# The first norm of x ahead of the splits of the first weights, and the constants fetched later, in a two-layer hybrid network

### What does this kernel compute?

```python
def rmsnorm(x, g):
    xf = x.astype(jnp.float32)
    y = xf * lax.rsqrt(jnp.mean(xf * xf, axis=-1, keepdims=True) + EPS)
    return (y * g.astype(jnp.float32)).astype(x.dtype)

def reference(...):
    cos, sin = rope_tables(x.shape[1], DA_DIM)
    for l in range(DEPTH):
        x = x + hybrid_mixer(rmsnorm(x, norm_mix[l]), w_in[l], ...)   # three kinds of attention
        x = x + memory_cross_attention(rmsnorm(x, norm_x[l]), rmsnorm(mem, norm_mem[l]), ...)
        h = rmsnorm(x, norm_ffn[l])
        x = x + (swiglu(h, ...) if l % 2 == 0 else moe_swiglu(h, ...))
    return rmsnorm(x, norm_final)
```

### What was edited?

In the first layer ScalarE splits only half 0 ahead of the norm's high halves, and halves 1 to 3 behind them. VectorE scales x without a split in between; it splits half 0 behind the scaling, then takes the norm's low halves, then splits halves 1 to 3. The second part of the constants is asked for at the step gd_q#1, behind the split of half 5, instead of right behind x. The fetch of the next gain row moves behind the splits of halves 1 to 3. The second layer is as it was.

```diff
@@ norm_high (ScalarE)
                     act.wait_ge(sem("norm_transposed"), 2 * i + j + 1)
                     copy(dst[:, j * 1024:(j + 1) * 1024], pb(4 + 2 * j, 2)).then_inc(sem("norm_hi"), 1)
+                if i == 0:
+                    for h in range(1, AHEAD):
+                        split(h)
@@ the loop over the steps (ScalarE)
                         if layer == 0:
-                            act.wait_ge(sem("x_in"), 16)
-                            act.dma_start(const[:, N_FIRST:], t["const"][:, N_FIRST:]).then_inc(sem("const_in"), 16)
                             norm_squares(layer, s)
-                        for h in range(AHEAD):
+                        for h in range(AHEAD if layer else 1):
                             split(4 * len(CHUNKS) * layer + h)
                     u, _, end = half_of(layer, s) if "#" in s else ("", 0, False)
                     for h in halves_ahead(layer, s):
                         split(h)
+                    if s == "gd_q#1" and layer == 0:
+                        act.dma_start(const[:, N_FIRST:], t["const"][:, N_FIRST:]).then_inc(sem("const_in"), 16)
@@ norm and norm_low (VectorE)
             def norm(layer, s):
-                if s == "norm_mix" and layer == 0:
-                    norm_scale(layer, s, lambda: split(0)).then_inc(sem("xn_ready"), 1)
-                    for h in range(1, AHEAD):
-                        split(h)
-                else:
-                    norm_scale(layer, s).then_inc(sem("xn_ready"), 1)
+                norm_scale(layer, s).then_inc(sem("xn_ready"), 1)

             def norm_low(layer, s):
                 i = 4 * layer + NORM_NO[s]
+                if i == 0:
+                    split(0)
...
                     low(where, slice(j * 1024, (j + 1) * 1024), pb(4 + 2 * j, 2)).then_inc(sem("norm_out"), 1)
+                if i == 0:
+                    for h in range(1, AHEAD):
+                        split(h)
```

### Where does the old version spend its time?

The page is one execution under the profiler, slowest core; times in us unless marked ns, Lnnn a source line. Parts: engine busy times, 40 slices in busy tenths (PEclk is TensorE's granted clock), DMA queues, the critical chain, the costliest instruction groups (busy, mean ns, idle before and its releaser), DMA issues.

```text
span 2100.9 us, 27373 instructions
## 1 busy us (share of the span) xinstructions
PE 1934.0 (92%) x10666; PEld 1677.1 (80%) x10666; DVE 1497.9 (71%) x1187; ACT 1212.6 (58%) x1052; POOL 35.9 (2%) x36
## 2 busy tenths in 40 slices
PE   6997998979996997998969999999999999999994
PEld 5887998858886896998957888888888888888883
DVE  4856557635543866557638888888888888888884
ACT  3553344534333544334527777777777777777773
POOL 1000000000000000000000000000000000000000
PEclk9999999989998999999989999999999999999997
DMA  6765334556633453334539999999999999999992
GB/s 209 252 239 181 121 99 136 168 170 204 195 102 120 147 154 111 104 107 131 181 130 349 391 361 394 356 391 371 374 391 353 394 353 395 363 381 386 361 390 109
DMA packets 239794, 531.57 MB, mean 253 GB/s; under 512 B 10388, under 2 KB 33144, under 8 KB 239592
## 3 DMA queue, kind: packets, MB, share of 16 engines
q1 hardware_dynamic: 232352, 502.83, 67.6%
q10 hardware_dynamic: 5944, 23.13, 3.0%
q0 software_dynamic: 1424, 4.56, 0.7%
HBM read 507.94 MB, written 22.54 MB: 253 GB/s over the span
## 4 chain that ended last, share of the span: by engine, by line
PE 79%; DVE 9%; issue 5%; ACT 5%; DMA 2%; POOL 0%; SPq 0%; DVEq 0%; POOLq 0%; ACTq 0%
PE psum L483 23%; PE psum L485 23%; PE psum L484 23%; PE psum L476 6%; PE psum L479 3%; DVE work_r L1369 3%; DVE work L1369 2%; ACT work_r L998 2%; ACT work L995 2%; DMA work<-in_w_in_dram 1%; DVE work L1441 1%; DVE work L1391 0%; DVE work L1754 0%; DVE s16b L1717 0%; ACT work L998 0%
## 5 line engine op out<-in xcount | busy, mean ns | idle before, releaser
L1369 DVE TENSOR_TENSOR work_r<-work,work_r 128x2048 fp32r<-128x2048 f32 (+1 forms) x569 | 1081.0, 1915 | 345.5 <-ACT work_r L998 344.3
L998 ACT ACTIVATE work_r<-work 128x2048 fp32r<-128x2048 f32 (+1 forms) x573 | 917.6, 1610 | 349.5 <-PE psum L485 299.4
L483 PE MATMUL psum<-work_r,work_r 128*128 128x512 f32 (+1 forms) x2920 | 1054.0, 361 | 32.5 <-DVE work_r L1369 18.2
L485 PE MATMUL psum<-work_r,work_r 128*128 128x512 f32 (+1 forms) x2920 | 1036.6, 355 | 0.0
L484 PE MATMUL psum<-work_r,work_r 128*128 128x512 f32 (+1 forms) x2920 | 1036.6, 355 | 0.0
L483 PEld LDWEIGHTS psum<-work_r,work_r 128*128 128x128 f32 x2920 | 559.9, 192 | 115.6 <-issue 20.6
L485 PEld LDWEIGHTS psum<-work_r,work_r 128*128 128x128 f32 x2920 | 559.1, 191 | 77.0
L484 PEld LDWEIGHTS psum<-work_r,work_r 128*128 128x128 f32 x2920 | 560.2, 192 | 71.6
L479 PE MATMUL psum<-const,work 128*128 128x128 f32 x714 | 106.3, 293 | 83.1 <-DVE work L1391 41.6
L479 PEld LDWEIGHTS psum<-const,work 128*128 128x128 f32 x714 | 91.2, 151 | 99.5 <-DVE work L1369 37.1
L998 ACT ACTIVATE work<-psum 128x1024 f32<-128x1024 f32 (+2 forms) x70 | 64.5, 934 | 139.3 <-PE psum L479 52.8
(11 more groups left out here) (129 smaller groups left out, 465.2 us busy)
## 6 DMA issues: line engine op xcount, KB each, us to landing
work<-in_w_gate_exp_dram SPq DMA_DIRECT2D x112, 1024.0 KB, 7.4
work<-in_w_up_exp_dram SPq DMA_DIRECT2D x112, 1024.0 KB, 8.0
work<-in_w_down_exp_dram SPq DMA_DIRECT2D x112, 1024.0 KB, 7.0
work<-in_w_in_dram SPq DMA_DIRECT2D x128, 512.0 KB, 4.1
work<-in_w_gate_dense_dram SPq DMA_DIRECT2D x22, 512.0 KB, 3.9
work<-in_w_up_dense_dram SPq DMA_DIRECT2D x22, 512.0 KB, 4.9
work<-in_w_down_dense_dram SPq DMA_DIRECT2D x11, 1024.0 KB, 5.0
token_rows<-work ACTq DMA_DIRECT2D x3, 3072.0 KB, 12.3
```

Source lines behind the costliest of these rows:

```text
L483: nc.tensor.matmul(o, a[0], b[0], start=first, stop=False, skip_group_check=not check)
L485: return nc.tensor.matmul(o, a[1], b[0], start=False, stop=last, skip_group_check=not check)
L998: return nc.scalar.activation(o, i, ACT.Copy)
L1369: return v.tensor_tensor(o, a, b, op)
```

### How long did it take before?

| what | value |
|---|---|
| median of 3 runs | 2099.63 us (2098.57 to 2101.2) |
| the profiled execution's own time | 2102.49 us |
| its span in the profile | 2100.9 us |
| mean granted clock of TensorE | 0.968 |
| TensorE busy | 1934.0 us (92%) |
| VectorE busy | 1497.9 us (71%) |
| ScalarE busy | 1212.6 us (58%) |
| TensorE busy from 30 to 60 us | 10.00 of each 10 us |
| moved by DMA | 531.57 MB, mean 253 GB/s |

### Did it help?

The kernel needs nearly the same time, 0.31% less.

The changed kernel took 2094.63 us (median of 9 runs, 2090.93 to 2095.2) against 2100.85 us for the kernel before (9 runs, 2097.46 to 2103.18): a ratio of 0.9969, with a 95% interval of 0.9959 to 0.9979. That is 6.5 us less (0.0031 x 2100.85), between 4.4 and 8.6 (the medians themselves are 6.2 us apart). The profiled executions have spans of 2100.9 before and 2093.0 after, 7.9 us apart, and granted clocks of 0.968 and 0.971. TensorE's busy time moved only from 1934.0 to 1931.2 us, so most of the gain (5.1 of the 7.9 us) lies in time in which TensorE stood idle.

A forecast was written before the change was run, and what follows sets the result against it. It took the chain from x through norm, transposes and halves to the first projection as the bound in the first 25 us; starting that 7.4 us sooner, less slack, gave 7.2 us and 2092.4 us, range 2088.5 to 2096.5.

The forecast's parts named there:

- The main cause: Before TensorE's steady work: VectorE scales x without waiting for weight half 0; first projection at about 17.6, 7.4 us sooner.
- Scaling from 10.0 us, 16 transposes of 3.64 us, one low half of 1.2 us: First layer's norm: scaling from about 10.0 (2.48 us), transposes 12.6 to 16.2, first low half another 1.2 us.
- Halves 1 to 3 in time for TensorE: Splits 1 to 3 follow the low halves, ready at 19.9, 21.1 and 22.4 us, in time for TensorE.
- Half 0 sooner without the constants ahead of it: Weight half 0 should land before the 12.4 us of now, without 1.5 MB of constants ahead.
- The stretch at half rate, expected again and counted as nothing: First projections at granted clock 0.50 again, shifted, counted as nothing; a shorter idle gap might save up to 2.6 us.
- The constants as a free move: Constants, 1.5 MB, about 4.2 us at 362 GB/s, asked for near 24 us, needed near 45; no cost counted.
- the sentence on the slow side: Constants hold up weight halves 6 to 9, low clock lasts longer: costs the 7 us and 5 more, 2105 us; slower 0.03.
- All that follows shifts by the same amount: Everything after the first projection should shift by 7.4 us less some slack, taken as 7.2.
- 7.4 less some slack: The first projection's gain of 7.4 us, less slack, carried to all that follows; taken as 7.2 us.

### Why the prediction held, and which of its steps did not

The prediction was 2092.4 us, 7.2 less; the measured ratio of 0.9969 is 6.5 us less. The main cause is the one that it gave: the first projection starts 7.20 us sooner, since the norm of x no longer waits for the splits of the first weights. But two of its steps missed, by about 3 us each, in opposite directions. In what follows a half is one of the 512 KB pieces of the mixer's weights, numbered in the order of use; gd_q is the first unit of projections, and the first convolution follows it on VectorE.

**The main cause: the norm no longer stands behind the splits of the first weights.** Predicted: the first projection at 17.6 instead of 25.03 us. Measured: 17.83, 7.20 us sooner. That it is the order is shown by undoing the other half of the change: with the new order and the constants fetched where they were, the first projection starts at 17.70 and the kernel takes 0.9974 of the time before (0.9962 to 0.9986). With the constants moved and the old order, it starts at 22.09, and the ratio is only 0.9986 (0.9977 to 0.9994). At the first projection the parts don't add up (7.33 and 2.94 us, against 7.20 for both), since both remove the same wait, that of the norm's low halves for the splits of halves 1 to 3. Beside the new order, the move of the constants gained nothing that the measured times show: the intervals around 0.9974 and 0.9969 overlap.

**Scaling from 10.0 us, 16 transposes of 3.64 us, one low half of 1.2 us.** All held: 10.17, 3.65, and 1.3 from 16.55 to 17.83. The start at 10.17 is in part luck: the scaling did not start when the power was known (9.42) but when the gain row had landed (1.62 us of idle before it, released by the DMA of norm_mix), a wait that the prediction did not name.

**Halves 1 to 3 in time for TensorE.** Predicted for 19.9, 21.1 and 22.4 us; the three splits ran from 18.82 for 3.48 us, so they ended at about 20.0, 21.2 and 22.3, and TensorE never paused.

**Half 0 sooner without the constants ahead of it: wrong, and harmless.** Its split on ScalarE started at 12.77 us against 12.42 before. There was room: the split was off the path once the norm went first.

**The stretch at half rate, expected again and counted as nothing: wrong by 2.6 us.** Before, gd_q took TensorE from 25.03 to 39.47 us (14.44 us, to its copy on ScalarE), with a granted clock of 0.50 until 31.02 us; after, from 17.83 to 29.63 (11.80 us) at 1.00. The prediction had named up to 2.6 us as possible if the idle gap got shorter, and left them out. TensorE idled 3.73 us between the transposes and the projection before, and 0.84 after; before, the full clock had come at 20.78 us and fell again at 24.19. Holding up only the low half, so that TensorE idled 3.51 us, brought the half rate back (2.9 us long, a cost of 1.28 us); holding up the transposes as well, so that the projection started at the same 20.4 us after a short gap, did not. Part of the 2.6 us is luck all the same. In the changed kernel the full clock came at 17.22 us, 0.6 us ahead of the projection, and the change does not see to that: with the constants moved and the old order, the gap was just as short (0.84 us), but the full clock came only at 25.56, and the projections ran at half rate for their first 3.5 us. The Trainium skill, in "TensorE: Matmul & The Clock Gate", section "What's actually happening", says that the engine's clock is halved by default and after it has been idle, and is released by activity. The trace agrees, for these gaps and for the start of the program: the first transposes came one each 0.213 us in all seven kernels, the spacing of half rate, and with the order alone it dropped to 0.11 us for the last of them, at 15.9 us, where that trace's first record of the full clock begins (15.89).

**The constants as a free move: wrong by 3.2 us.** The prediction had the second part of the constants asked for near 24 us, 4.2 us long, needed near 45, and so without a cost; their harm to halves 6 to 9 stood only in the sentence on the slow side. Asked for at 24.38 us, they were in flight for 9.2 us, while halves 6 to 11 were in flight too. Half 8, whose slot in SBUF came free at 23.93, took 9.7 us; its split stands ahead of the first convolution on VectorE, so the lead of 9.84 us at gd_q's copy (29.63 against 39.47) shrank to 6.67 at the convolution (35.94 against 42.61). This is shown by moving the fetch from behind the split of half 5 to behind the split of half 8: half 8 was there when its split was due (30.23), and the convolution started at 32.44, 10.17 us sooner than in the kernel before. At the end the two could not be told apart: 0.9962 (0.9949 to 0.9974) against 0.9969 (0.9959 to 0.9979). The Trainium skill, in "DMA: Bandwidth & Descriptors", section "Issuing engines are not separate DMA queues", says that transfers issued by different engines run on the same 16 DMA engines and interleave. The trace agrees: the constants were issued by ScalarE and the halves by SyncE, and from 24 to 34 us the DMA share was 1.00 at 356 GB/s, with half 8 at 9.7 us instead of at most 6.6 with the constants behind it.

**All that follows shifts by the same amount.** This held from the convolution on: 6.67 us there, between 5.3 and 7.0 up to 385 us, 6.97 at 655 us, 6.98 at 1075 us. How steady it was is no rule: with the constants fetched behind half 8 the lead went from 10.17 at the convolution to 12.88 and 11.05 at the same two norms, and with the order alone from 7.40 to 9.94 and 5.22, one profile each. The sum at the convolution is 7.20 + 2.64 - 3.17 = 6.67 us, where the prediction had 7.4 less some slack. That the two misses nearly cancel is luck in its size, but they are not independent: they lie one behind the other. With gd_q at half rate its copy would have come 2.64 us later, at 32.3, still ahead of half 8 at 33.71, and the convolution could have started at 35.94 all the same (an estimate from these rows; no run had the early start with half rate). The nearest two runs bear this out in part: with only the low half held up (half rate) and with the transposes held up (full rate), the copies of gd_q came 1.33 us apart (33.48 and 32.15), and the convolutions, both behind the wait for half 8, 0.69 apart (39.70 and 39.01). Whether those 0.69 us are the clock's or the scatter of one transfer is open.

### What carries over to other kernels?

At the start of a kernel, put the work that has all its inputs first in each engine's order, and the work that waits for a transfer behind it: an in-order engine that waits for weights holds up a norm that needs none. When a transfer is moved out of the way, look at what is in flight where it goes: here 1.5 MB with 20 us to spare still took 3 us from a weight half that had none, and the move itself gained nothing that the times show. Add up the lead at several marks along the trace (first matmul, first copy out, first convolution, later norms): a lead that matches at the end can hide a gain and a loss on the way. And where a clock of 1.00 stands in the profile, hold it against the spacing of equal matmuls.

### What did the runs show of the hardware?

At the start of the program TensorE ran at half rate in all seven kernels, though the profile's clock column says 1.00 there: the trace has no record of the clock yet, and the column counts that as full. The first 16 transposes came one each 0.213 us; later in the kernel before, transposes come mostly 0.10 to 0.12 us apart where 1.00 is on record and 0.21 where 0.50 is. The first record of the full clock begins at 20.78 us in the kernel before, at 17.22 in the changed one, between 15.89 and 18.73 in four of the variants, and at 25.56 in the one with only the constants moved.

From there the rate of the first projections followed the idle gap before them. After 3.73 and 3.51 us of idle the clock had fallen again (at 24.19 and 19.91 us) and the rate was half for 6.0 and 2.9 us. After 0.84 to 1.00 us of idle it was full in four kernels (starts at 17.49, 17.70, 17.83 and 20.35 us). In the fifth with a short gap (start at 22.09 us, the constants moved in the old order) the full clock had not come yet, and the rate was half for 3.5 us. The full clock came 2.95 to 4.42 us behind the first transpose in six kernels and 8.51 us in that one; why so late there stays open, with one profile of each kernel.

The windows of that kernel show what the column hides: 1.00, where the matmuls go one each 0.21 us, 6 or 7 in 1 us, against 10 or 11 at full rate:

```profile
23.00:24.00 1.00, 1.00 (x7) 1.00 (x7) 0.92 (x7) 0.00 (x0) 0.00 (x0) 1.00 1.05 377
24.00:25.00 1.00, 1.00 (x6) 1.00 (x6) 0.79 (x1) 0.00 (x0) 0.00 (x0) 1.00 1.03 414
...
26.00:27.00 1.00, 1.00 (x11) 1.00 (x10) 0.00 (x0) 0.17 (x1) 0.00 (x0) 1.00 0.75 180
```

Where the two differ, as here, the spacing of equal matmuls shows the rate.
